# Input stage of a two-block model: the latent product taken on scaled x, one channel tile at a time, with the row factor and the shift applied to its result

### Which function is being tuned?

```python
mod = silu(c) @ ada_w + ada_b                  # c is one row of 1024
sh_m, sc_m, ... = split(mod, 6)
h = rmsnorm(x, g_mix) * (1 + sc_m) + sh_m      # x is 1024 tokens x 1024 channels
c_q, c_kv, k_idx, w_idx = split(h @ w_in, [256, 512, 576])   # w_in: 1024 x 584
c_q, c_kv = rmsnorm(c_q, g_cq), rmsnorm(c_kv, g_ckv)
q_idx = c_q @ w_qi                             # 8 heads of 64
rel = relu(einsum('qhd,sd->qhs', q_idx, k_idx))
score = einsum('qh,qhs->qs', w_idx * scale, rel)             # causal
# the 256 best keys of each query by score, attention over them, a feed-forward,
# and a second block follow; nothing of them is touched
```

### What does the change do?

The blocks from `start` to `index_scores` become one block, `front`, in which every engine runs its whole list. The product takes x times gain (no row factor, no shift). Gain and shift of a channel tile are reduced from two rows of `ada_w` as they land. The row factor (from the squares of x) multiplies the product's result, and the shift enters as a column, shift @ w_in, that one-column products make. The first pass takes three of the five tiles (key and w_idx, c_q twice), the second the two of c_kv. Scores go head by head over all query tiles, and the next head's queries are made among them. The bias rows of the later attention are copied by ScalarE in the loop.

```diff
-                start(c, d, work, norm1, window)
-                dense(c, d["a_w_in"], 5, KT, ...)
-            norm(c, tiles_of(z, 2), 2, T, ..., hi=ckv_hi, lo=ckv_lo)
-                    dense(c, d["a_w_qi"], IDX_HEADS, 2, tiles_of(cq_hi), tiles_of(cq_lo), 2, T, ...)
-                    split_keys(c, z, ki_hi, ki_lo)
-                    index_scores(c, qi, ki_hi, ki_lo, z, score)
-                select_keys(c, d, score, z[:, :, :].rearrange("p a n -> p (a n)"), mask)
+                cq_hi, cq_lo, ckv_hi, ckv_lo, mask, window, score = front(c, d, work, first, idx)
+                select_keys(c, d, score, mask)
...
+def front(c, d, work, first, idx):
+    RING, RAW, NQT = 5, 4, QT - FIRST_SCORED
...
+        def _(sp):
+            sp.dma_start(c_row, d["c_row"]).then_inc(c_loaded, 16)
+            ada_row(0, SC_M)
+            sp.dma_start(x[:, 0, :], d["xT"][:, 0, :]).then_inc(x_s[0], 16)
...
+            for k in range(1, KT):
+                ada_row(sc_at[k], SC_M + k)
+                sp.dma_start(x[:, k, :], d["xT"][:, k, :]).then_inc(x_s[k], 16)
+                if k >= RAW:
+                    sp.wait_ge(w1_lo_s, k - RAW + 1)
+                    sp.wait_ge(biased, k - RAW + 1)
+                sp.dma_start(w1_raw[k % RAW][:, :], d["a_w_in_1"][k]).then_inc(w1_s[k % RAW], 16)
+                ada_row(sh_at[k - 1], SH_M + k - 1)
...
+            bias.store(sp)
+            sp.dma_start(w2_raw[:, :, :], d["a_w_in_2"]).then_inc(w2_s, 16)
...
+        def _(pe):
...
+            for k in range(KT):
+                bias.product(pe, k)
+                pe.wait_ge(xg_lo_s, k + 1)
+                pe.wait_ge(w1_lo_s, k + 1)
+                first_products(k, 0)
+                if k == KT - 1:
...
+                    total(0, acc, S[:, 0, 0:8], added, KT - 1)
+                first_products(k, 1)
+                mm = first_products(k, 2)
+                if k:
+                    shift_products(k - 1)      # three products of one column
+            mm.then_inc(p1_s, 1)
+            shift_products(KT - 1)
+            pe.wait_ge(w2_s, 16)
...                                             # 16 products of one column
+            pe.wait_ge(tree_s, 1)
+            spread(0, S)
+            pe.wait_ge(rs_s, 2)
+            kv_products(0, S, (0, 1))
+            pe.wait_ge(tq_s, 1)
+            total(1, acc, B[:, 0, :], added2, 1)
...                                             # w_idx turned
+            kv_products(1, A, (0,))
+            pe.wait_ge(w_done, 1)
+            spread(1, B)
+            kv_products(1, A, (1,))
+            query(0)
+            for h in range(IDX_HEADS):
+                for i in range(NQT):
+                    dot(h * NQT + i)
...                                             # h == 0: total(2), spread(2) for c_kv
+                    if h and i == 2 and h + 1 < IDX_HEADS:
+                        query(h + 1)
+                if h == 0:
+                    query(1)
...
+        def _(act):
...
+            for k in range(KT):
+                split_x(k)
+                if k + 1 < KT:
+                    split_w(k + 1)
+                bias.copy(act, k)
+                square(k)
...
+        def _(dve):
...
+            for k in range(KT):
+                scale(k)                        # one ada row reduced, then gain
+                if k:
+                    shift(k - 1)                # one ada row reduced, then shift
+                dve.wait_ge(xg_hi_s, k + 1)
+                dve.wait_ge(gain_s, k + 1)
+                nc.vector.scalar_tensor_tensor(x_lo[:, k, :], x[:, k, :], c.gain[:, k:k + 1], f32(x_hi[:, k, :]),
+                                               ALU.mult, ALU.subtract).then_inc(xg_lo_s, 1)
+                if k:
+                    dve.wait_ge(squared, k + 1)
...
+                    nc.vector.tensor_tensor(acc[:, :], sq[0][:, :] if k == 1 else acc[:, :], sq[k % 2][:, :], ALU.add)\
+                        .then_inc(added, 1)
...                                             # row factor on c_q and key, norm and split of c_q
+            query(0)
+            add_score(0)
...                                             # heads 0: with norm of c_kv
+            for h in range(1, IDX_HEADS):
+                if h == 1:
+                    query(1)
+                for i in range(NQT):
+                    add_score(h * NQT + i)
...
+                    if i == 4 and h + 1 < IDX_HEADS:
+                        query(h + 1)            # low half of one head's queries
```

More of the change, by code:

```diff
@@ L98, in f32, with setup @@
     return ap.bitcast(F32)
-def setup(c, d):
+def setup(c):
     nc, ctx = c.nc, c.ctx
@@ L112, in setup @@
     c.sinks = c.sb(ctx, "sinks", [P, 8])
[L113 to L139, removed]
 class Modulation:
@@ L180, in sum @@
         dve.wait_ge(self.summed, 1)
[L183 to L308, removed]
-            dve.wait_ge(self.hi_s, k + 1)
-            if self.bias is None:
-                op = nc.vector.tensor_tensor(self.lo[:, k, :], scaled[k % 2], f32(self.hi[:, k, :]), ALU.subtract)
-            else:
-                op = nc.vector.scalar_tensor_tensor(self.lo[:, k, :], scaled[k % 2], self.bias(k),
-                                                    f32(self.hi[:, k, :]), ALU.add, ALU.subtract)
-            op.then_inc(self.out_s, 1)
-        dve.wait_ge(self.spread_s, 1)
-        for k in range(kts):
-            if k >= 2 and self.hi is not None:
-                dve.wait_ge(self.out_s, k - 1)
-            if k >= 2 and self.add_to is not None:
-                dve.wait_ge(self.out_s if k % 2 else self.even_s, k // 2)
-            to, made = (scaled[k % 2], self.scaled_s) if self.write_to is None else (self.write_to(k), self.out_s)
-            nc.vector.scalar_tensor_tensor(to, self.src(k), gain(k), self.spread[:, 0:self.width], ALU.mult,
-                                           ALU.mult).then_inc(made, 1)
-            if self.hi is not None and k:
-                split(k - 1)
-            if self.add_to is not None and k % 2:
-                dve.wait_ge(self.scaled_s, k + 1)
-                nc.vector.tensor_tensor(self.add_to(k), scaled[1], self.add_to(k), ALU.add).then_inc(self.out_s, 1)
-        if self.hi is not None:
-            split(kts - 1)
-        if self.add_to is not None:
-            dve.wait_ge(self.even_s, kts // 2)
-            dve.wait_ge(self.out_s, kts // 2)
-        else:
-            dve.wait_ge(self.out_s, kts)
-    def sync(self, sp):
-        if self.store is not None:
-            for k in range(self.kts):
-                sp.wait_ge(self.out_s if k % 2 else self.even_s, k // 2 + 1)
-                sp.dma_start(self.store(k), self.add_to(k)).then_inc(self.stored, 16)
-            sp.wait_ge(self.stored, 16 * self.kts)
@@ L348, in norm @@
-def norm(c, *args, **kwargs):
-    with ExitStack() as st:
-        n = Norm(c, st, *args, **kwargs)
-        with c.nc.Block() as block:
-            @block.sync
-            def _(sp):
-                n.sync(sp)
-            @block.scalar
-            def _(act):
-                n.scalar_first(act)
-                n.scalar(act)
-            @block.gpsimd
-            def _(pool):
-                n.gpsimd(pool)
-            @block.tensor
-            def _(pe):
-                n.tensor(pe)
-            @block.vector
-            def _(dve):
-                n.vector(dve)
@@ L375 @@
-class Split:
-    def __init__(self, c, src, hi, lo, kts):
-        self.c, self.src, self.hi, self.lo, self.kts = c, src, hi, lo, kts
-        self.hi_s, self.lo_s = c.sem("split_hi"), c.sem("split_lo")
-    def wait_tile(self, eng, k):
-        eng.wait_ge(self.lo_s, k + 1)
-    def scalar_first(self, act):
-        pass
-    def scalar(self, act):
-        for k in range(self.kts):
-            self.c.nc.scalar.copy(self.hi[:, k, :], self.src(k)).then_inc(self.hi_s, 1)
-    def gpsimd(self, pool):
-        pass
-    def tensor(self, pe):
-        pass
-    def vector(self, dve):
-        for k in range(self.kts):
-            dve.wait_ge(self.hi_s, k + 1)
-            self.c.nc.vector.tensor_tensor(self.lo[:, k, :], self.src(k), f32(self.hi[:, k, :]), ALU.subtract)\
-                .then_inc(self.lo_s, 1)
-        dve.wait_ge(self.lo_s, self.kts)
@@ L561 @@
 ROWS = QT - FIRST_SCORED
-def index_scores(c, q, k_hi, k_lo, z, score):
-    nc = c.nc
-    with ExitStack() as st:
-        w = c.sb(st, "w_idx", [P, QT, IDX_HEADS])
-        rel = [c.sb(st, f"rel{i}", [P, T]) for i in range(3)]
-        dots = [c.ps(st, f"dots{i}", [P, T]) for i in range(3)]
-        w_ps = c.ps(st, "w_ps", [P, QT, IDX_HEADS])
-        turned, w_done, dotted, rel_s, summed, masked = (c.sem(n) for n in (
-            "w_turned", "w_scaled", "dots_done", "relu_done", "score_summed", "score_masked"))
-        uses = [(qt, h) for qt in range(FIRST_SCORED, QT) for h in range(IDX_HEADS)]
-        with nc.Block() as block:
-            @block.tensor
-            def _(pe):
-                for qt in range(QT):
```

(218 more changed lines are left out.)

530 lines of the change are left out of this document (410 added, 120 removed).

### What did one profiled run look like?

How to read it: one execution, slowest core, us unless ns; L and a number is a source line. 1 busy time by engine, 2 the same in 40 slices (tenths; PEclk the granted TensorE clock), 3 DMA queues, 4 the chain that set the end, 5 groups by cost and what they waited for, 6 DMA issues and landing times. The chain is left out here.

```text
span 2619.2 us, 31300 instructions
## 1 busy us (share of the span) xinstructions
PE 2397.5 (92%) x11671; PEld 2023.0 (77%) x11671; DVE 1356.3 (52%) x2163; ACT 881.9 (34%) x1365; POOL 571.5 (22%) x434
## 2 busy tenths in 40 slices
PE   2867969988999999999999998789999999999996
PEld 1655968877788888888888888777778888888885
DVE  6338976566564444444443766473753333333336
ACT  2126865555342111111111655375521111111112
POOL 0101212221432222222221311104222222222212
PEclk9978559999999999999999999899999999999997
DMA  7001420001321111111111011003111111111101
GB/s 259 25 16 37 156 76 16 16 22 61 123 79 46 43 47 47 48 48 48 48 48 49 26 32 33 25 1 100 62 57 49 48 48 48 48 48 48 48 24 65
DMA packets 44885, 141.88 MB, mean 54 GB/s; under 512 B 5728, under 2 KB 9984, under 8 KB 44672
## 3 DMA queue, kind: packets, MB, share of 16 engines
q1 hardware_dynamic: 44800, 140.77, 16.4%
HBM read 134.98 MB, written 5.77 MB: 54 GB/s over the span
## 5 line engine op out<-in xcount | busy, mean ns | idle before, releaser
L408 PE MATMUL down<-g_hi,o_hi 128*128 128x512 f32 (+1 forms) x704 | 273.4, 388 | 2.3 <-DVE work L1856 1.3
L409 PE MATMUL down<-g_lo,o_hi 128*128 128x512 f32 (+1 forms) x704 | 272.4, 387 | 0.0
L410 PE MATMUL down<-g_hi,o_lo 128*128 128x512 f32 (+1 forms) x704 | 272.4, 387 | 0.0
L1843 DVE TENSOR_TENSOR relu<-relu 128x1024 f32<-128x1024 f32 x32 | 39.6, 1238 | 330.9 <-ACT relu L1706 330.9
L408 PE MATMUL up<-m_hi,i_hi 128*128 128x512 f32 x480 | 187.3, 390 | 1.3 <-DVE m_lo L1831 1.3
L409 PE MATMUL up<-m_lo,i_hi 128*128 128x512 f32 x480 | 186.8, 389 | 0.0
L410 PE MATMUL up<-m_hi,i_lo 128*128 128x512 f32 x480 | 186.8, 389 | 0.0
L1858 DVE TENSOR_TENSOR work<-down,work 128x512 f32<-128x512 f32 x224 | 147.4, 684 | 56.9 <-PE down L410 56.9
L408 PEld LDWEIGHTS down<-g_hi,o_hi 128*128 128x128 f32 x704 | 134.1, 190 | 29.5 <-DVE work L1856 1.7
L409 PEld LDWEIGHTS down<-g_lo,o_hi 128*128 128x128 f32 x704 | 134.0, 190 | 26.5
L2829 DVE SCALAR_TENSOR_TENSOR x<-down,mod,x 128x512 f32<-128x512 f32 x160 | 120.0, 750 | 66.4 <-PE down L410 64.4
(11 more groups left out here) (481 smaller groups left out, 5850.4 us busy)
## 6 DMA issues: line engine op xcount, KB each, us to landing
ada<-in_ada_w SPq DMA_DIRECT2D x32, 512.0 KB, 3.5
i_raw<-in_w_ff SPq DMA_DIRECT2D x32, 512.0 KB, 3.5
o_raw<-in_w_ff SPq DMA_DIRECT2D x32, 512.0 KB, 3.5
work<-in_f_w_u SPq DMA_DIRECT2D x22, 512.0 KB, 3.5
work<-in_f_w_v SPq DMA_DIRECT2D x22, 512.0 KB, 3.6
work<-in_f_w_out SPq DMA_DIRECT2D x22, 512.0 KB, 4.4
ada_row<-in_ada_rows SPq DMA_DIRECT2D x16, 512.0 KB, 9.4
wo_raw<-in_a_w_o SPq DMA_DIRECT2D x16, 512.0 KB, 3.6
```

The lines of the kernel that those rows point to most:

```text
L408: nc.tensor.matmul(out, w_hi, x_hi, start=start, stop=False)
L409: nc.tensor.matmul(out, w_hi, x_lo, start=False, stop=False)
L410: return nc.tensor.matmul(out, w_lo, x_hi, start=False, stop=stop)
L1843: nc.vector.tensor_tensor(r[:, :], r[:, :], r[:, :], ALU.mult).then_inc(square_s, 1)
```

### What were the times without the change?

| what | us |
|---|---|
| median of 3 runs | 2621.56 |
| the profiled execution, its own time | 2620.94 |
| its span, first to last instruction | 2619.2 |
| busy in the span: PE / DVE / ACT / POOL | 2397.5 / 1356.3 / 881.9 / 571.5 |
| busy from 0 to 65: PE / DVE / ACT | 17.95 / 40.94 / 13.27 |
| busy from 100 to 130: PE / DVE / ACT | 30.00 / 3.67 / 2.11 |
| busy from 130 to 165: PE / DVE / ACT | 16.69 / 12.20 / 7.44 |
| busy from 200 to 230: PE / DVE / ACT | 28.09 / 23.90 / 21.23 |
| a 512 KB row of c, from issue to landing | 3.4 |

### Faster or slower?

New time over old: 0.985, so faster.

The changed kernel takes 2581.65 us (median of 4 runs, 2580.80 to 2582.82) against 2621.06 us before: a ratio of 0.985, 95% interval 0.9838 to 0.9863, or 39 us less. The forecast was 2550 us with a range of 2530 to 2572.

The account below looks back on a forecast made before the run. VectorE was taken to pace the channel loop and its own passes to stay among the scores; first scores at 107 us, selection near 180 instead of 252.4, so 2621.6 - 72 = 2549.6, say 2550 us, range 2530 to 2572.

Parts of the forecast that it names:

- The program behind the stage: Everything from selection's first count on: claimed untouched, so what the change saves before it comes off the end, 72 us.
- the waits between the score passes: From first score to selection: some 12 us of waits, in the first head and at head changes.
- the low halves of the queries of seven heads: VectorE work now standing between its score passes: seven low halves, 8.6 us.
- the norm and split of c_kv: VectorE work now standing between its score passes: 5 us.
- The first score: End of the way through loop, c_kv products and first query (104 us): first scores at 107 us.
- the loop over the channel tiles: Start of the new stage: VectorE paces it from about 11 us, last first-pass product ends near 65 us.
- the way to the c_kv products: Between loop and second pass: one-column products, spread and copy, so the c_kv products start near 76 us.
- 16 one-column products: On TensorE behind the loop: at most 0.44 us each, 3.5 to 7 us for 16.
- The forecast's 6 to 6.5 us for a tile of the loop: Per channel tile: four VectorE passes at about 1.22 us, with waits 6 to 6.5 us.
- The rival of a slow TensorE: TensorE's products stay 0.43 us apart in short bursts: some 90 us more, about 2640 us; chance of slower 0.02.

### Why was the prediction wrong?

**What the time is made of.** The forecast was 2550 us, 72 us less than before; measured were 39 us less. The first score pass starts 84.8 us earlier (118.4 instead of 203.2 us), and the change gives back 46.1 us of that because the scores now take 93.9 us instead of 47.8. The program behind the stage is unchanged (2366 us in both), as the prediction took it.

**The step that failed: the waits between the score passes.** The prediction kept VectorE as the pace of the scores. It left VectorE's score passes at 47.8 us and added the low halves of the queries of seven heads (VectorE's pass that takes the rounded high half off the queries; 8.6 us), the norm and split of c_kv (5 us) and 12 us of waits, 73 us from the first score to selection. Measured were 95 us. VectorE's own work was near the forecast, 57.6 us of the 93.9 against 61.4; the term for the waits was mis-sized, 36.3 us instead of 12. The first head's waits were about 11 us, so nearly the whole allowance was used up there. The following seven heads then waited another 25.2 us for the rectified dots (TensorE's products of queries and keys, which ScalarE hands on). VectorE does not pace them: each head is one closed chain through three engines. The low half of the next queries stands on VectorE behind the fifth of six passes; that pass needs a dot that TensorE makes only behind the products of these same queries; and TensorE cannot begin the next head without the low half. At a granted clock of 1.00 the chain takes 10.27 us, where VectorE's own work is about 6.5. With VectorE's low half moved ahead by two passes it took 8.27 us a head and the kernel 2569.4 us; with ScalarE's copy of the queries moved ahead by one pass too, 7.26 us and 2564.8 us, with the same list on TensorE and the same granted clock. From the first score to selection this last kernel took 74.2 us, close to the 73 of the forecast. So the order in the lists is the main cause of the missing time: 21 of 32 us by the traces (17 by the medians, 20 by the ratios). Some 5 of the 21 us, an estimate from the periods, are slow spacing of TensorE, of which more below; the same edit took it away in all but one head. The Trainium skill, "PSUM — Partial Sum Buffer", section "Engine vs sequencer instructions", says that the queues of ScalarE and VectorE are strictly first in, first out; the trace agrees, as in one head ScalarE has finished the copy at 202.27 us, and VectorE still stands 0.70 us for its fifth pass and makes that pass before it takes the low half at 204.31.

**Two heads ahead did not help.** With the queries made two heads ahead the time stayed at 2582.0 us. The products must wait for the one accumulator, which the same low half sets free, so the chain still closes and is only shorter by the three dots at its start: 8.84 us instead of 10.27 in the one head at a granted clock of 1.00. The heads behind it ran at 0.83 to 0.84 and took 10.4 us, and nearly all of the gain was lost; why TensorE stayed slow there is open, as no pause of it from 164 to 195 us was longer than 0.63 us. The Trainium skill, "Perfetto Trace Analysis", section "Matmuls", advises to rotate independent groups of products through several accumulator banks, so that emptying one overlaps filling the next. The trace of a kernel with all queries in one series and two accumulators in turn agrees: its low halves stood 2.7 us apart, the time of twelve products at 0.23 us, so that copy and low half were hidden; no run made that series in one accumulator.

**The first score: forecast 107, measured 118.4 us.** Of these 11 us the loop over the channel tiles gives 3 (its products end at 68.2 instead of 65), and the way to the c_kv products 5 more (they begin at 83.8 instead of 76). On that way stand 16 one-column products, which bring in the shift, and the spread of the row factor over the partitions. TensorE waits until 71.36 for the weights of the former, which are loaded only once the last bias row is copied. It then makes them in 6.99 us, the top of the 3.5 to 7 us forecast, and the spread in 3.75, both at a granted clock of 0.50. The remaining 3 us lie behind, in part in the slow start of the c_kv products (0.43 us apart from 84.38). The forecast's 6 to 6.5 us for a tile of the loop held: from the first to the last split of x it was (57.89 - 12.22) / 7 = 6.5 us.

**The rival of a slow TensorE** took place in part. The forecast's strongest way to slower was that the products stay 0.43 us apart throughout; it was held unlikely because the old first pass came to 0.23 us in spite of gaps. Those gaps were 0.86 us; here TensorE stood 3.33 us at a head change. The slow spacing came in single stretches: four heads took 11.6 to 11.9 us against 10.27, some 6 us in all. The Trainium skill, "TensorE: Matmul & The Clock Gate", section "HAM oscillation — how this bites in real kernels", describes a kernel whose waits for DMAs drop the array back to its lower clock, so that bursts start slow. The trace agrees in part: in these four heads stretches ran at 0.42 to 0.43 us between starts against 0.23 in steady work, with a granted clock of 0.83 to 0.86 from 140 to 180 us. But behind the same pauses of 3.33 us the heads from 185 us on stayed at 0.23 us and a granted clock of 1.00, and no run shows what decided between the two. It was not the main cause: at a granted clock of 1.00 the changed order still took 10.27 us a head.

**Where the 85 us came from.** Taking the product on scaled x while rows still land is worth about 17 us: with the products of the first pass held back until all of x was split the kernel took 2599.9 us. The rest of the 85 us is in the merging of the blocks (in the kernel before the queries alone stood from 169 to 197 us ahead of the first score); how it divides was not tried.

### What carries over to other kernels?

When work of a next step is put between passes of the present one, write down for one period what each engine's list waits for, and follow it until it closes on itself: the period is the sum of that chain if it is longer than the busiest engine's work. What the next step needs first has to stand early in every engine's list, ahead of passes that themselves need what is queued behind it. Overlap is worth its price only after that: here a plain series of queries followed by scores (2564.4 us) beat the interleaved order (2581.7 us), and was as good as that order with copy and low half moved ahead (2564.8 us).

### What did the runs show of the hardware beyond that?

The 16 one-column float32 products took 6.99 us behind a pause of 1.78 us, at a granted clock of 0.50, and 3.62 us directly behind other products, at 1.00, so even products with almost no columns follow TensorE's spacing. Score passes were cheaper head by head than inside one query tile: the 42 adding passes of seven heads took 38.7 us in the kernel with all queries ahead of them, two passes of c_kv included, where the 42 of the kernel before took 43.6 us. In the old order each pass waits for the sum of the pass before it, in the new one for that of six passes earlier; that this makes the difference was only read from the code, not tried.
